# Dividing the forget chain of five heads around the low half of the next weight tile

### What does this kernel compute?

```python
h = rms_norm(x)
u, v, q, f_logit, i_val, g_out, gate_a, gate_b = split(h @ w_in)
f = lb + (1 - lb) * sigmoid(f_logit);  k = 1 - f
# S_t = diag(f_t) S_{t-1} + k_t^T v_t ;  o_t = S_t^T q_t   (per head, 128 x 128 state)
merged = sigmoid(gate_a) * (a @ w_branch_a) + sigmoid(gate_b) * ((norm(o) * silu(g_out)) @ w_branch_b)
x = x + merged @ w_out
x = x + (silu(h2 @ w_gate) * (h2 @ w_up)) @ w_down
```

### What was edited?

`forget(h)` is divided in two functions. For heads 2 to 6 the gates stay at the own step where the whole chain stood, and scan and difference move to the next step of the order (a gates step). At each step the splits of the step are issued before these calls, so the splits of that next step now stand between the gates and the scan. Heads 0, 1 and 7 keep both parts together. The other engines' programs are the same.

```diff
             def forget(h):
+                forget_gates(h)
+                forget_keys(h)
+
+            def forget_gates(h):
                 f = fgt[h % 2]
                 dve.wait_ge(f_sig, h + 1)
...
                 nc.vector.tensor_scalar(f[:, OWN:T], f[:, OWN:T], one_minus_lb[:, h:h + 1], lb[:, h:h + 1],
                                         ALU.mult, ALU.add).then_inc(f_ready, 1)
+
+            def forget_keys(h):
+
+                f = fgt[h % 2]
                 dve.wait_ge(f_ready, h + 1)
                 if h:
                     dve.wait_ge(k_ready, h)
...
                 elif at == ("g", 3):
-                    forget(2)
+                    forget_gates(2)
+                elif at == ("F3", 2):
+                    forget_keys(2)
...
                 elif at == ("ga", 2):
-                    forget(3)
+                    forget_gates(3)
+                elif at == ("F4", 1):
+                    forget_keys(3)
...
                 elif at == ("v", 2):
-                    forget(4)
+                    forget_gates(4)
+                elif at == ("F5", 1):
+                    forget_keys(4)
...
                 elif at == ("u", 4):
-                    forget(5)
+                    forget_gates(5)
+                elif at == ("F6", 3):
+                    forget_keys(5)
...
                 elif at == ("gb", 3):
-                    forget(6)
+                    forget_gates(6)
+                elif at == ("F7", 2):
+                    forget_keys(6)
```

### What does the profiler show before the change?

One profiled execution on the slowest core, in us unless ns is written; L12 is line 12 of the kernel. 1 busy time (PEld: TensorE's weight loads), 2 busy tenths in 40 slices (PEclk: granted clock), 3 DMA queues, 4 the chain that ended last, 5 costly groups with the idle time before them and its releaser, 6 DMA issues.

```text
span 427.2 us, 5239 instructions; the slowest of 8 cores (423.0 to 427.2 us)
## 1 busy us (share of the span) xinstructions
PE 410.5 (96%) x1962; PEld 340.0 (80%) x1962; DVE 306.2 (72%) x334; ACT 244.1 (57%) x273; POOL 9.3 (2%) x24
## 2 busy tenths in 40 slices
PE   6999999989999999999999999999999999989994
PEld 6787888868878798887788888889878788878873
DVE  2893855546579955978798545464889999788894
ACT  3966311535558735685455135354778697677772
POOL 2000210000000001000000000000000000000000
PEclk9899999999999999999999999999999999999999
DMA  8784161356757526776465153577999999999941
GB/s 184 234 224 147 51 148 50 110 187 180 219 163 236 186 89 184 264 210 206 140 203 186 49 196 149 196 224 238 320 325 326 334 334 307 335 343 317 334 154 49
DMA packets 25000, 88.97 MB, mean 208 GB/s; under 512 B 2960, under 2 KB 3344, under 8 KB 24976
## 3 DMA queue, kind: packets, MB, share of 16 engines
q1 hardware_dynamic: 23904, 85.47, 62.5%
q0 software_dynamic: 928, 3.15, 3.3%
q10 hardware_dynamic: 144, 0.02, 0.0%
HBM read 88.10 MB, written 0.53 MB: 207 GB/s over the span
## 4 chain that ended last, share of the span: by engine, by line
PE 74%; DMA 11%; DVE 7%; ACT 3%; issue 3%; SPq 1%; ACTq 0%; DVEq 0%
PE proj L1429 11%; PE proj L1431 11%; PE proj L1433 11%; DMA raw<-w_stream 9%; PE proj L1378 4%; PE proj L1380 4%; PE proj L1382 4%; PE proj L1307 3%; PE proj L1309 3%; PE proj L1308 3%; PE ps_b L1471 3%; DMA raw<-x_t 2%; PE ps_b L1307 2%; PE ps_a L1307 2%; PE ps_b L1309 2%
## 5 line engine op out<-in xcount | busy, mean ns | idle before, releaser
L516 ACT CAST w_hi<-raw 128x1024 fp32r<-128x1024 f32 (+1 forms) x78 | 80.7, 1042 | 95.6 <-PE proj L1433 35.0
L783 DVE TENSOR_TENSOR w_lo<-raw,w_hi 128x1024 fp32r<-128x1024 f32 (+1 forms) x78 | 93.4, 1214 | 57.8 <-ACT w_hi L516 57.8
L783 DVE TENSOR_TENSOR late_split<-late_raw,late_split 128x1024 fp32r<-128x1024 f32 x33 | 39.8, 1217 | 0.0
L516 ACT CAST late_split<-late_raw 128x1024 fp32r<-128x1024 f32 x33 | 34.4, 1053 | 7.2 <-DMA late_raw<-w_stream 7.2
L1378 PE MATMUL proj<-h_hi,w_hi 128*128 128x512 f32 x112 | 35.9, 402 | 0.0
L1380 PE MATMUL proj<-h_lo,w_hi 128*128 128x512 f32 x112 | 34.8, 392 | 0.0
L1382 PE MATMUL proj<-h_hi,w_lo 128*128 128x512 f32 x112 | 34.6, 390 | 0.0
L1429 PE MATMUL proj<-w_hi,h_hi 128*128 128x512 f32 x96 | 30.2, 396 | 2.8 <-DVE w_lo L783 2.8
L783 DVE TENSOR_TENSOR late_split<-late_raw,w_hi 128x1024 fp32r<-128x1024 f32 x22 | 26.8, 1218 | 4.4 <-ACT w_hi L516 4.3
L1431 PE MATMUL proj<-w_lo,h_hi 128*128 128x512 f32 x96 | 29.6, 390 | 0.0
L1433 PE MATMUL proj<-w_hi,h_lo 128*128 128x512 f32 x96 | 29.6, 389 | 0.0
(11 more groups left out here) (265 smaller groups left out, 814.8 us busy)
## 6 DMA issues: line engine op xcount, KB each, us to landing
raw<-w_stream SPq DMA_DIRECT2D x97, 512.0 KB, 5.0
late_raw<-w_stream SPq DMA_DIRECT2D x55, 512.0 KB, 10.2
raw<-x_t SPq DMA_DIRECT2D x8, 512.0 KB, 5.2
raw<-w_stream SPq DMA_DIRECT2D x2, 384.0 KB, 9.5
spatial<-w_spatial POOLq DMA_DIRECT2D x1, 512.0 KB, 5.3
hgrn_g<-rows POOLq DMA_DIRECT2D x1, 512.0 KB, 8.5
mixed<-rows POOLq DMA_DIRECT2D x1, 512.0 KB, 6.1
ln_b<-rows POOLq DMA_DIRECT2D x1, 512.0 KB, 6.9
```

What stands on the lines that cost most here:

```text
L516: nc.scalar.copy(hi[:, cols], src[:, cols]).then_inc(w_hi_ready, 1)
L783: nc.vector.tensor_tensor(lo[:, rest], src[:, rest], f32(hi[:, rest]), ALU.subtract).then_inc(w_lo_ready, 1)
```

### What were the times without the change?

| | |
|---|---|
| runs of the kernel | 428.54 and 482.18 us (the second with one die at a lower clock) |
| profiled execution | 428.92 us, span 427.2 us (cores 423.0 to 427.2) |
| TensorE matmul | busy 410.5 us (96%) |
| VectorE | busy 306.2 us (72%) |
| ScalarE | busy 244.1 us (57%) |
| granted TensorE clock, by core | 0.992 to 0.999 |
| DMA | mean 208 GB/s |

### Faster or slower?

Change in run time: -0.53%.

The kernel with the change took 426.69 us (median) against 428.85 us before, a ratio of 0.9947 with a 95% interval of 0.9929 to 0.9965: a small but clear gain of about 2.2 us. Its profiled execution took 426.45 us.

The account below looks back on a forecast made before the run. TensorE, busy for 96% of the span, was taken to bound the woven stages; gaps of 0.65 + 0.40 + (1.72 - 0.3) = 2.5 us won back take 428.5 us to 426.2, 8 times in 10 between 424.6 and 428.7.

Parts of the forecast that it names:

- the low half of one weight tile: In heads 2, 3 and 5, TensorE's gaps stand behind forget chains on VectorE; moving one low half before the scan ends them.
- 2.5 us of gaps won back: Woven stages: 0.65 + 0.40 + (1.72 - 0.3) us of TensorE's gaps at heads 2, 3 and 5, nearly all on the path.
- Head 2's gap of 0.65 us: First of three TensorE gaps in the trace, put down to a low half behind head 2's forget chain; counted as fully won.
- The idle column: TensorE's recorded idle pieces of 0.65, 0.40 and 1.72 us, 2.8 us together, taken as the time to win back.
- The return of 0.3 us at the keys of head 5: Difference ends 1.2 us later, near 203.8; TensorE wants it at 203.5, so some 0.3 of the 1.72 us returns.
- That the stages behind would move along: Stages behind are gated by slots TensorE frees, so they move with it; a late transfer may keep some tenths.
- The slower side: VectorE waits for ScalarE's high half, delaying scan and difference: 2.8 us lost over three heads, 431.3 us; slower by over 2%: 0.02.

### Why was the prediction right, and where its terms were off?

**The cause.** It was forecast that the low half of one weight tile, put ahead of scan and difference, would end TensorE's waits behind the chain, and only those. That is the main cause of the measured gain. With head 5 alone divided, the stage from the scaling of head 2 to that of head 7 took 126.8 us instead of 128.4 on most cores; with heads 2 and 3 alone 128.0; with heads 4 and 6 alone, where the kernel before had no such wait, 128.4 to 128.6, no gain. The parts, 1.6 + 0.4 + 0, make up the 2.0 us of the whole change.

**The time.** Forecast 426.2 us from 428.5, measured 426.69 from 428.85: 2.3 us less forecast, 2.2 measured. That they lie so close is partly luck. The forecast rests on 2.5 us of gaps won back, and three sizes in that sum were off and partly cancelled:

- *Head 2's gap of 0.65 us was counted as if every core had it.* The sum was read from core 3 alone, the slowest one of the kernel before. There ScalarE had waited 4.4 us for a transfer and cast the high half at 110.89 us, and the head's sigmoid behind it came at 111.85; on core 5 they began at 105.75 and 106.70. The chain began at 115.02 us against 111.03, 4.0 us later, where the whole core lagged by only 1.6, and neither core 5 nor any other core but this one had a gap at head 2. It belongs to one core's late transfer in one execution: in the two runs that leave the chain of head 2 as it was, none of the sixteen cores had it.
- *The idle column was taken as the price of a gap.* On core 5 the gap of head 5 reads 1.34 us, but by the starts of the matmuls, 0.45 us apart where nothing waits, it cost 1.59, and that of head 3 reads 0.21 and cost 0.45. That is 0.25 us more for each gap, and the three gaps of core 3 (0.65, 0.40 and 1.72 in the column; 0.89, 0.65 and 1.96 by the starts) show the same. So a typical core gained 1.59 + 0.45 = 2.0 us, where the sum had 0.65 + 0.40 + 1.42 = 2.5. The page "TensorE: Matmul & The Clock Gate" of the Trainium skill, in "Step-by-step: what each phase is for", says that the draining of one matmul is hidden under the filling of the next only in an unbroken stream; the trace agrees as far as records of 0.62 us start 0.45 us apart in an unbroken stream, an overlap of some 0.16 us that is missing at a gap.
- *The return of 0.3 us at the keys of head 5.* It was forecast that the difference, now 1.2 us later, would make TensorE wait 0.3 us before it transposes the keys. The new wait exists. It was 0.70 us on core 3 of the changed kernel, 0.3 on core 0, and on the other six only 0.2 or 0.3 us of a weight load, which on core 5 cost the matmuls nothing: they start at 201.71 and 202.17 us, 0.46 apart as in an unbroken stream.

On core 3 itself, by the starts, the three gaps had cost 3.5 us, not the 2.8 of the column, and new waits took back 1.4, not 0.3: 0.9 for the keys of head 5 and 0.5 for the low half ahead of its gates. The balance of 2.1 us is what the stage of that core fell, from 129.9 to 127.8. Both new waits follow a high half that came late because ScalarE waited 1.2 us for a transfer at 188.50; no run takes this delay away.

**That the stages behind would move along.** They did: from the last scaling to the end a core took 193.0 us in the mean before (191.7 to 194.8 from core to core) and 192.5 after (191.3 to 193.9).

**The slower side.** It was feared that VectorE might come to the low half before ScalarE had cast its high half, and hold the scan back. In the changed kernel the moved low half begins at once behind the gates at all five heads of core 5, with no idle. On four other cores it did come before the high half, once each, at head 2 or 3, and waited 0.18 to 0.59 us; no wait of TensorE for the keys of these heads followed. The two gate instructions in front of it (0.34 and 0.74 us) cover most of the time to the cast: with the chain left whole and moved behind the low half, VectorE stood idle 1.49 us at head 2 before it. TensorE hardly felt that, since the keys had slack (on core 2 of that form the difference of head 2 ended at 118.15 us and its transposes began at 119.66). In a later run this form took 424.76 us where the divided one took 424.08 and the kernel before 426.20 on the same chip, a difference between the two forms that the intervals do not separate.

**Why the order matters at all.** Scan and difference are 3.1 us on VectorE, and the engine does not pass over an instruction. The page "PSUM — Partial Sum Buffer" of the Trainium skill, in "Engine vs sequencer instructions", says that the queues of ScalarE, VectorE and GpSimd are strictly first in, first out. The trace agrees: before the change, at head 5 of core 5, the low halves began at 199.45 us, right behind a difference that the transposes took up only at 202.27, and TensorE stood still for them until 200.82.

### What carries over to other kernels?

Where an engine works in order and feeds the bottleneck, look at what stands ahead of the piece that the bottleneck waits for, and put the piece with the nearest deadline first: here the low half of the next tile before a scan of 2.0 us, at no added work, for 0.5% of the kernel. The gain is the sum of the waits behind those places and nothing for places without one, so read them one by one, and on several cores, since the slowest core may owe a wait to its own late transfer. For gains of a microsecond or two among cores that differ by 4, measure a stage between two instructions that every core has.

### What did the runs show of the hardware?

- The spans of the eight cores in one execution fall apart by 4 us (423.0 to 427.2 before, 420.2 to 424.7 after), with cores changing places between executions, while the woven stage took 128.4 us on five of the eight cores in the kernel before.
- Each of five gaps of TensorE at the full clock (three on core 3, two on core 5, kernel before) cost 0.24 to 0.25 us more than its recorded idle time: the first pair behind it takes 0.70 us instead of 0.62, the one after starts 0.54 us later instead of 0.46, and the rest lies in the overlap with the pair before.
- A gap can be followed by a lower clock. With heads 2 and 3 alone divided, core 1 idled 1.85 us behind an unbroken stream, and in the 3.7 us behind it the granted clock was 0.54 (0.50 from 202 to 204 us, the level of 1.2 GHz); pairs took up to 1.05 us instead of 0.62, and the stage 2.3 us more than on the other cores. A gap of 1.84 us on another core, with head 5 alone divided, and the gap of 1.72 us in the kernel before had a granted clock of 1.00 behind them. What made the difference stays open.
- The scan takes 2.03 us for 896 columns, the difference over as many columns 1.09. The page "DVE: opcode table, instruction layouts, handler registers and perf-mode slots" of the Trainium skill, in "6. Datapath and trigger behaviour", gives the scan half throughput; the two rows agree with that (2.03 / 1.09 = 1.9).
